# A two-layer hybrid decoder step: TensorE's filler products taken out

## The edit

`keep_warm` and its calls go: 6 products behind the S5 transposes (two layers), 18 in each of the three layer norms that TensorE helps with ahead of the experts, 8 ahead of the expert passes, 74 in all. Each call's wait for a PSUM tile goes with it; the products behind keep their own waits.

```diff
                     turn_over(ps[:, P * r:P * r + P], sfin_d[:, r, :, :], P,
                               filled if r else None)
-                keep_warm(("yt", l, 3), 6)
                 project([("glu", l, m) for m in range(4)], [("glu", l)], yT, lambda k: pe.wait_ge(y_ready, 4 * l + k + 1))
...
-            def keep_warm(key, n):
-
-
-                wait_emptied(pe, key)
-                for _ in range(n):
-                    mm(bank[tiles.bank[key]][:, 0:P], ident[:, :], ident[:, :], True, True)
...
                     mm(ps[:, 0:T], avg[:, :], mT[:, k, :], k == 0, k == KD - 1, filled if k == KD - 1 else None)
-                keep_warm(("mean", l, which), 18)
...
-            keep_warm(("logits",), 8)
             for owner in "ad":
                 pe.wait_ge(emptied[owner], tiles.count[owner])
```

## The program it belongs to

```python
for l in range(DEPTH):                                   # DEPTH = 2
    m_p, ... = token_mix(y_p, ...)                       # prompt; the same for the 8 sample rows
    y_p = layer_norm(ALPHA * y_p + m_p, ln1_g[l], ln1_b[l])
    if l % 2 == 0:
        f_p = swiglu(y_p, w_ffn_gate[j], w_ffn_up[j], w_ffn_down[j])
    else:
        f_p = moe_swiglu(y_p, w_router[j], b_router[j], w_moe_gate[j], w_moe_up[j], w_moe_down[j])
    y_p = layer_norm(ALPHA * y_p + f_p, ln2_g[l], ln2_b[l])

def layer_norm(x, g, b):
    mu = jnp.mean(x, axis=-1, keepdims=True)
    var = jnp.mean(jnp.square(x - mu), axis=-1, keepdims=True)
    return (x - mu) * lax.rsqrt(var + LN_EPS) * g + b

def ssm_mixer(...):
    ...
    y = jax.nn.gelu(y.reshape(bsz, L, SSM_WIDTH))
    out = y * jax.nn.sigmoid(y @ w_glu + b_glu)
```

## Baseline

| what | value |
|---|---|
| time, median of 3 (lowest to highest) | 1771.05 us (1766.61 to 1775.63) |
| the profiled execution's own time, its span | 1766.4 us, 1764.6 us |
| mean granted TensorE clock | 0.979 of full |
| TensorE busy | 1707.0 us, 97% of the span |
| VectorE, ScalarE busy | 67%, 48% |
| TensorE in the chain that ended last | 89% |
| filler products in the trace | 148 records (two to a product), 174.8 to 718.1 us |
| granted clock, 718.3 to 721.6 us and 721.6 to 728.6 us (ahead of the expert passes) | 1.00, 0.50 |

### Profiler output for the unedited kernel

How to read it: one execution, slowest core, us unless ns; L and a number is a source line. 1 busy time by engine, 2 the same in 40 slices (tenths; PEclk the granted TensorE clock), 3 DMA queues, 4 the chain that set the end, 5 groups by cost and what they waited for, 6 DMA issues and landing times.

```text
span 1764.6 us, 23037 instructions
## 1 busy us (share of the span) xinstructions
PE 1707.0 (97%) x8571; PEld 1396.7 (79%) x8571; DVE 1181.1 (67%) x1272; ACT 852.4 (48%) x740; POOL 52.8 (3%) x89
## 2 busy tenths in 40 slices
PE   7998999999999899999999999999999999999994
PEld 3886888888868778788888888888888888888883
DVE  6924324521121323788898888998998988988986
ACT  1221020000021121677777777777777677777771
POOL 2010000002000000200000000000000000000001
PEclk9998999999999999899999999999999999999997
DMA  8243444446423324499899899899999998998990
GB/s 256 103 136 84 128 128 144 148 152 157 151 78 111 121 76 143 146 360 373 311 365 386 309 365 383 301 374 356 332 369 335 347 380 322 353 379 310 366 348 25
DMA packets 228468, 441.67 MB, mean 250 GB/s; under 512 B 21712, under 2 KB 65664, under 8 KB 228398
## 3 DMA queue, kind: packets, MB, share of 16 engines
q1 hardware_dynamic: 210688, 432.06, 69.1%
q0 software_dynamic: 2432, 5.34, 1.5%
q10 hardware_dynamic: 15294, 3.52, 1.1%
HBM read 437.06 MB, written 1.93 MB: 249 GB/s over the span
## 4 chain that ended last, share of the span: by engine, by line
PE 89%; DVE 6%; issue 3%; ACT 1%; DMA 0%; DVEq 0%; ACTq 0%; POOL 0%
PE bank L1393 85%; PE bank L1403 3%; DVE w_lo L836 2%; DVE ssm L836 2%; DVE r_all L836 1%; ACT y_hi L773 1%; DVE ssm L1205 0%; DMA wide<-in_x_sample_dram 0%; DVE y_lo L1295 0%; DVE wide L1065 0%; DVE ssm L1356 0%; DVE scr L836 0%; DVE wide L836 0%; DVE ssm L1366 0%; DVEq L1205 0%
## 5 line engine op out<-in xcount | busy, mean ns | idle before, releaser
L836 DVE TENSOR_TENSOR w_lo<-weights,w_hi 128x2048 fp32r<-128x2048 f32 x336 | 765.2, 2289 | 99.6 <-ACT w_hi L782 95.4
L782 ACT ACTIVATE w_hi<-weights 128x2048 fp32r<-128x2048 f32 x336 | 644.4, 1920 | 190.6 <-PE bank L1393 190.5
L1393 PE MATMUL bank<-w_hi,xg_hi 128*128 128x512 f32 x896 | 357.9, 399 | 2.5 <-DVE xg_lo L836 1.1
L1393 PE MATMUL bank<-w_hi,xg_lo 128*128 128x512 f32 x896 | 351.0, 392 | 0.0
L1393 PE MATMUL bank<-w_lo,xg_hi 128*128 128x512 f32 x896 | 350.1, 391 | 0.0
L1393 PE MATMUL bank<-xT,weights 128*128 128x264 f32 x1344 | 303.4, 389 | 0.0
L1393 PEld LDWEIGHTS bank<-xT,weights 128*128 128x128 f32 x1344 | 257.1, 192 | 45.9 <-issue 1.7
L1393 PEld LDWEIGHTS bank<-w_hi,xg_hi 128*128 128x128 f32 x896 | 168.9, 189 | 42.0 <-DVE w_lo L836 4.7
L1393 PEld LDWEIGHTS bank<-w_hi,xg_lo 128*128 128x128 f32 x896 | 168.7, 188 | 37.0
L1393 PEld LDWEIGHTS bank<-w_lo,xg_hi 128*128 128x128 f32 x896 | 169.2, 189 | 33.0
L1393 PE MATMUL bank<-w_hi,hidT_hi 128*128 128x512 f32 x448 | 175.0, 391 | 0.0
(11 more groups left out here) (267 smaller groups left out, 1354.7 us busy)
## 6 DMA issues: line engine op xcount, KB each, us to landing
weights<-in_w_moe_gate_dram SPq DMA_DIRECT2D x112, 1024.0 KB, 6.8
weights<-in_w_moe_up_dram SPq DMA_DIRECT2D x112, 1024.0 KB, 6.8
weights<-in_w_moe_down_dram SPq DMA_DIRECT2D x112, 1024.0 KB, 6.4
weights<-in_w_in_dram SPq DMA_DIRECT2D x24, 1024.0 KB, 5.2
weights<-in_w_ffn_gate_dram SPq DMA_DIRECT2D x11, 1024.0 KB, 5.3
weights<-in_w_ffn_up_dram SPq DMA_DIRECT2D x11, 1024.0 KB, 5.3
weights<-in_w_out_dram SPq DMA_DIRECT2D x8, 1024.0 KB, 5.1
weights<-in_w_ffn_down_dram SPq DMA_DIRECT2D x8, 1024.0 KB, 5.1
```

Source lines behind the costliest of these rows:

```text
L782: act.activation(w_hi[s % PAIRS][:, :], ring_slot[:, :], ACT.Copy).then_inc(w_hi_ready, 1)
L836: return dve.tensor_tensor(out, a, b, op)
L1393: ins = pe.matmul(out, lhsT, rhs, start=start, stop=stop, skip_group_check=True)
```

## Forecast, written ahead of the run

The prediction took TensorE, busy 97% of the span, to bound the kernel. Its sum was 1771 - 3 (earlier starts) + 10 (layer norms) + 4 (behind S5) = 1782 us, range 1768 to 1793.

## On the chip

New time over old: 1.0032, so close to no change.

The kernel without the fillers takes 1775.84 us (median of 8, 1774.61 to 1777.12) against 1770.96 us (median of 8, 1764.05 to 1775.63): ratio 1.0032, 95% interval 1.0016 to 1.0047. It is slower by 4.9 us between the medians, 5.7 us by the ratio. Ratios and counts of executions here leave out the few in a slow state, and a ratio need not equal the quotient of the two medians, because the times of one kernel fall into groups. The time is inside the predicted range and on the predicted side, but the loss is only about half of the 11 us forecast, and a change of less than half a per cent, which the prediction held less likely than a greater loss.

What follows compares the result with a forecast made beforehand.

Steps and rivals of the forecast that it cites:

- the fillers held work back: Three layer norms and two S5 places: fillers delay the next product by 0.7 and 0.5 us; removal returns about 3 us.
- behind the S5 transposes: Behind the S5 transposes, twice: clock already low, an idle 2 us keeps it low longer; 4 us of loss counted.
- the layer norms: Three layer norms: without fillers, about 3 us idle makes the clock fall, costing 3.3 us each, 10 us in all.
- ahead of the experts: Ahead of the experts: the clock falls to 0.50 even with the fillers, so nothing was counted.

## Looking back

### Why the prediction was right in direction and twice too large

**The main cause.** The kernel without fillers is 0.32% slower, 5 to 6 us, mostly because of the eight products ahead of the expert passes: with those alone taken out it took 1775.54 us against 1770.14 us (ratio 1.0036, 1.0021 to 1.0050), and with those alone kept and the other 66 out 1770.34 us against 1770.13 us (1.0007, 0.9994 to 1.0020). Without them TensorE idles 2.92 us, waiting for the `pick` matrices from VectorE, ahead of the product that opens the gather (the products that pick each expert's rows), not 0.96 us, and in both traces without them the granted clock is at 0.50, 1.2 GHz, through the whole gather: from the transposes of the logits to the first scatter product it took 27.8 and 28.4 us in the two kernels without them, and 23.9 to 26.8 us, in the mean 25.1 us, in five with them. The two traces whose clock took the same course up to there, one with only these eight fillers and one with none, differ by 4.5 us in this stretch (23.88 and 28.35 us).

**Right: the fillers held work back, and by the size forecast.** The prediction gave back 0.7 us a layer norm and 0.5 us behind each S5 part. The norm's variance to the next product went from 7.65 us to 6.97 us where the clock stayed up, and from the S5 transposes to the next product from 3.15 us to 2.54 us.

**Right: behind the S5 transposes.** The prediction took the clock to be low already and to stay low longer, for 4 us less about 1 us of earlier start. In layer 0 it stayed at 0.50 until about 183 us and not 179 us, and the next 32 products took 9.37 us, not 8.00 us. Over the stretch to the layer norm the two layers lost 0.8 and 1.2 us in the mean of the traces, against 3 us forecast for both. The time of the kernel with only these fillers out, 1772.53 us against 1770.14 us (1.0013, 0.9995 to 1.0032), agrees and doesn't prove it.

**Wrong: the layer norms, forecast at 10 us less 2 us.** Every norm was to pay 3.3 us for half a clock. This term failed in three ways. First, the fall behind the idle stretch doesn't come every time: in three kernels with the fillers out it came in four of nine norms, and cost 1.8 to 3.0 us (in the second norm the next 48 products took 22.63 or 23.81 us for 20.86 us). With the fillers it came in none of fifteen, so they seem to prevent it there. Second, the clock also fell ahead of them, in the variance products (5.49 us for 3.80 us): in four of nine norms without fillers, and in three of fifteen with them, one of these in the unchanged kernel. No filler behind these products can stop that, and all seven of these falls lie in the four traces in which a stretch ahead of every filler had already taken 61.1 to 61.4 us and not 58.6 to 59.0 us. Third, a fall moves: in all five traces with the fillers the clock fell some 45 to 50 us after the start of the second norm's variance products, inside the next layer's mixer (0.63 and 0.52 in the kernel before from 530 to 534 us, with TensorE busy all the time), and in none of the three traces without them, where it had fallen at that norm. So up to the next layer's state transposes the kernels without fillers took 0.9 us less in the mean. Over the three norms the traces sum to 0.3 us, and with only the layer norms' fillers out the kernel took 1766.85 us against 1770.14 us (0.9991, 0.9979 to 1.0004): no loss.

**Wrong: ahead of the experts, forecast at nothing.** The prediction saw the clock fall to 0.50 in the trace of before and concluded that the fillers there do nothing. That trace was one of two outcomes: with the eight products in place, three of five traces show 1.00 through the whole gather, the second trace of the unchanged kernel among them. Without them both traces show the worse one, and of 11 executions with only these eight taken out none is below 1768 us, where 17 of 34 of the kernel before are. Twelve products, which fill the last 0.96 us of idle time, gave 23.84 us for the stretch and 1765.43 us against 1770.13 us (0.9987, 0.9975 to 0.9998).

So the sum came out within the range because an error of 8 us too much at the layer norms was partly offset by one of 3 us or more too little ahead of the experts: that is luck, and the slowdown came mostly from the place that the prediction had put at nothing.

**The clock gate.** The Trainium skill, page "TensorE: Matmul & The Clock Gate", section "HAM oscillation — how this bites in real kernels", tells of a kernel whose waits for DMAs between groups of products make the gate drop back, so that each next group starts slow. The traces here agree for a wait for VectorE: one of 2.92 us for `pick` was followed by 17 us at 0.50. But not every wait did it: with 0.96 us there the clock stayed at 1.00 through the gather in three of five traces.

**What stays open.** For the eight products ahead of the experts the means of the traces give 3.0 us, and the times 5.4 us between the medians (6.4 us by the ratio). The profiled execution of the kernel without these alone was its fastest, 1768.01 us, and there is no trace of one in its group at 1775 us. The 4.5 us by which the two traces of equal course differ would take an execution of the kernel before from its group at 1770 to 1772 us to there, but that this is what happens is not shown. Two runs of equal kernels differed by 0.13% (1.0000 to 1.0026), so the smaller terms, S5 and the gain of twelve products, rest on traces and not on the time. What sends an execution on one or the other course ahead of the first filler isn't known, and why the same wait brings a fall in one execution and not in the next was not tested.

### What to carry to other kernels

Take two or more traces of a kernel whose clock falls in short stretches before pricing anything at such a place: a fall seen once, or not seen once, is one draw, and the spread of the times (here 1764 to 1776 us for one kernel) tells that there are others. Judge filler products place by place and against the idle time that they leave: here taking 54 of them out of the layer norms cost no time that could be measured, and taking 8 out ahead of the experts cost as much as taking all out. That the clock no longer falls where a filler stands is not yet a gain: in the layer norms it fell elsewhere in its place. And compare two traces only where they had the same course of the clock up to the place in question.

### What the runs showed of the hardware that was not expected

- With the same instructions the granted clock took different courses. From the first S5 state transposes of layer 0 to those of the final state, code that no kernel here changed, the eight traces took either 58.6 to 59.0 us or 61.1 to 61.4 us. The spans of the first four are 1762.7 to 1766.2 us, those of the others 1769.8 to 1777.4 us.
- Which later stretches ran at half the clock went along with that early course: variance products took 5.49 us and not 3.80 us in 7 of 12 layer norms of the four traces with the longer early stretch, with and without fillers behind them, and in none of 12 of the other four.
- A busy TensorE did not bring the clock back at once. In the kernel without fillers it stayed at 0.50 from 726 to 743 us, though TensorE was busy for 1.94 to 2.00 us of each 2 us from 726 to 736 us.
- What the experts do behind their first scatter product took 1026.5 to 1027.1 us in all eight traces. Nearly all the spread of this kernel arises in the first 750 us.
